# A four-stage encoder layer on one core: work moved across its three stage boundaries

## The chip, the core and the metric

The kernel runs on one NeuronCore of a Trainium2 chip. Its engines are TensorE (PE; its weight loads are listed apart as PEld), VectorE (DVE), ScalarE (ACT), GpSimd (POOL) and SyncE (SP, which here only issues transfers). They share a 128-partition on-chip memory (SBUF); PE writes to the accumulation memory (PSUM), and 16 DMA engines move data to and from the chip's main memory. The metric is the device time of one execution in microseconds (us), the median of the timed runs. Beside it stands one execution recorded by the hardware profiler.

## What is computed

One encoder layer over two sequences, of 1024 tokens (prompt) and 2048 tokens (sample), in float32, 1024 wide:

```python
h = rms_norm(x, norm_in)
q, k, v, z_attn, z_ssd, xbc, dt_f, dt_b = split(h @ w_in)
y_ssd  = ssd_branch(z_ssd, xbc, dt_f, dt_b, ...)   # centred conv on xbc, forward and backward
                                                   # chunked scans, D skip, silu(z) gate, rms_norm
y_attn = dilated_mixture(rotary(q), rotary(k), v) * silu(z_attn)   # windows 128, 512, 2048
                                                   # at dilations 1, 4, 16, 16 heads of 64
x = x + concat(y_ssd, y_attn) @ w_out
y = rms_norm(x, norm_f)
```

## The kernel before

The program has four stages. Each is one block: a function in which every engine has its own list of instructions in fixed order, tied by semaphores. At a block's end all five engines meet, and only then does any start the next block. An engine that still waits for a transfer at the end of its list holds all of them.

Each large product is done in three passes, high by high, high by low and low by high: a float32 matrix is split into a rounded part ("hi") and the rest ("lo"). For weights, a transfer brings a raw piece, ACT or POOL rounds it to hi, and POOL subtracts it from the raw piece to get lo. Only then can PE use it.

**Front** (`front_phase`): token-major columns (z_ssd, v), convolution channels and time steps, for three blocks of 1024 tokens, in units of 24 matmuls of 512 columns. It has 21 weight loads; POOL splits them ahead of PE, and has done the last one some 80 us ahead of the stage's end. At the end SP waits for all its stores.

**Late** (`late_phase`): 144 units, which compute q, k (with rotation by a table, `rope`) and z_attn channel by channel, from 72 weights of 128 columns in a ring of four slots. PE takes two units from each weight in each half of a block. Into these slots the scans are woven by hand: the backward scan takes one chunk of 128 tokens in each of the first 24 slots (POOL's `weigh`, PE's `add_back`, DVE's `back_step`), the forward scan five slots per chunk. Each chunk of the forward scan ends with `diagonal` on PE, `gated` on DVE (two products), `norm` on ACT (square with a sum, logarithm, exponential), `finish` on DVE (a scaling) and `store_y` on SP. For the last chunk all that stands after the last unit, and SP then waits for these stores.

**Attention** (`attention_phase`): 16 visits (a pair of heads of one sequence, the long one first), in steps of 128 queries, 48 steps a visit for the long sequence. At its start POOL clears the pads beside k and builds five masks, SP waits for the pads and loads q and k of visit 0 (eight transfers), then v. POOL gathers q and k by dilation for the later patterns of a visit (`set_all_apart`). Meanwhile the first half of w_out is fetched and split, a row block per visit (`OutWeights`).

**Output** (`output_phase`): 24 tiles of 128 tokens. Per tile: turn y_ssd on PE (`turn`, b = 0), round and subtract (`high` on ACT, `low_part` on DVE), merge the three patterns' results on DVE (`merge`, with an exponential on ACT in the middle), turn that (`turn`, b = 1), gate it (`gated`), round and subtract, and two products of 48 matmuls (`product`, b = 0 and 1) into one accumulator. Then come `residual`, `norm` and the store. In the loop the turn of the next tile's y_ssd stands between the two products of a tile, and the next tile's merge runs on DVE while PE multiplies. At the stage's start the second half of w_out is fetched by ACT through a ring of two raw row blocks, rounded by ACT and subtracted by POOL.

## Time and profile before

| | us |
|---|---|
| median of three timed runs (3748.42 to 3755.35) | 3749.71 |
| the profiled execution's own time | 3740.76 |
| its span | 3739.2 |
| its mean granted TensorE clock, share of full speed | 0.981 |
| PE busy, of the span | 3572.1 (96%) |
| DVE, ACT, POOL busy | 2067.0, 1443.2, 1505.7 |

The stages, from the engines' timelines (us from the span's start):

| boundary | last matmul ends | first instruction of the next stage | first matmul of the next stage |
|---|---|---|---|
| front to late | 1055.44 | 1058.73 | 1069.71 |
| late to attention | 2250.80 | 2262.14 | 2275.09 |
| attention to output | 3120.74 | 3124.28 | 3131.28 |
| output to the end | 3728.77 | | |

A timeline row gives start, duration, engine, source line, operation, the tiles written and read, and how many were merged. Behind it, in brackets, stands the idle time of that engine ahead of the row, with what ended it. A group of matmuls given as one row starts with its first and ends with its last. The product rows hold 8 matmuls, so six rows make one product.

### The profile page before, as it was taken

How to read it: one execution, taken by the hardware profiler on the slowest of the kernel's cores; microseconds unless marked ns; L12 is line 12 of the kernel's file. 1: busy time of each engine (PE TensorE's matmuls, PEld its weight loads, DVE VectorE, ACT ScalarE, POOL GpSimd, SP SyncE). 2: the span in 40 equal slices, each digit the busy share in tenths (PEclk: the TensorE clock that was granted, in tenths of full speed). 3: DMA queues.
4: the chain of work that ended last, by engine and by line, in shares of the span. 5: the costliest groups of instructions: out<-in, count | busy, mean ns of one | idle time of the engine just before them, and what ended most of it. 6: DMA issues, size and time to landing. Idle time of an engine off the chain costs nothing. (4 is left out here: it accounts for less than half of the span.)

```text
span 3739.2 us, 57842 instructions
## 1 busy us (share of the span) xinstructions
PE 3572.1 (96%) x20917; PEld 2806.4 (75%) x20917; DVE 2067.0 (55%) x4446; ACT 1443.2 (39%) x3718; POOL 1505.7 (40%) x1386
## 2 busy tenths in 40 slices
PE   6999999999988899999999997999999995999998
PEld 5887887887766577777777775777777774888887
DVE  2283065228435443554355435888888885555554
ACT  3123122312211034223432345878878884222222
POOL 4444444445245664676466643423423332000000
PEclk9999999999989999999999998999999997999999
DMA  4434343423245645444554335654643444444443
GB/s 163 172 102 141 124 134 101 135 83 96 72 161 192 202 138 191 136 147 137 163 183 130 126 116 140 155 131 120 155 115 111 137 127 153 155 156 156 156 157 102
DMA packets 366929, 520.82 MB, mean 139 GB/s; under 512 B 23308, under 2 KB 253268, under 8 KB 364628
## 3 DMA queue, kind: packets, MB, share of 16 engines
q1 hardware_dynamic: 330131, 402.15, 34.1%
q0 software_dynamic: 27072, 94.39, 8.6%
q10 hardware_dynamic: 9472, 20.97, 1.6%
q8 instruction: 152, 2.49, 0.3%
q14 instruction: 102, 0.83, 0.1%
HBM read 333.52 MB, written 183.89 MB: 138 GB/s over the span
## 5 line engine op out<-in xcount | busy, mean ns | idle before, releaser
L1816 ACT ACTIVATE attn_p_sb<-attn_p_sb,attn_o_sb 128x256 f32<-128x256 f32 (+1 forms) x1152 | 535.1, 466 | 183.3 <-DVE attn_o_sb L1850 177.9
L1850 DVE CUSTOM_DVE_ANT_0 attn_p_sb<-attn_s_ps,attn_mask 128x256 f32<-128x256 f32 (+1 forms) x1152 | 368.8, 376 | 43.7 <-PE attn_s_ps L1749 43.6
L1097 PE MATMUL late_out<-h_hi,late_w_hi 128*128 128x512 f32 x1152 | 339.4, 438 | 16.1 <-POOL late_w_lo L876 14.6
L1640 POOL COPY attn_q_apart<-attn_q 128x128 f32<-128x128 f32 (+2 forms) x256 | 136.4, 533 | 523.9 <-PE attn_s_ps L1749 517.8
L287 POOL TENSOR_TENSOR front_w_hi<-front_w_raw,one 128x1024 fp32r<-128x1024 f32 x80 | 152.8, 1910 | 473.4 <-PE front_out L582 468.9
L1097 PEld LDWEIGHTS late_out<-h_hi,late_w_hi 128*128 128x128 f32 x1152 | 221.1, 194 | 111.8 <-issue 56.3
L476 DVE SCALAR_TENSOR_TENSOR front_acc<-front_chan,front_consts,front_acc 128x1024 f32<-128x1024 f32 (+2 forms) x144 | 295.3, 2050 | 5.1
L1097 PE MATMUL late_out<-h_hi,late_w_lo 128*128 128x512 f32 x1152 | 287.1, 392 | 0.0
L1097 PE MATMUL late_out<-h_lo,late_w_hi 128*128 128x512 f32 x1152 | 284.5, 389 | 0.0
L1762 PE MATMUL attn_pt_ps<-ident,attn_p_sb 128*128 128x128 f32 x1920 | 278.7, 282 | 0.4 <-ACT attn_p_sb L1816 0.4
L876 POOL TENSOR_TENSOR late_w_lo<-late_w_raw,late_w_hi 128x512 fp32r<-128x512 f32 x144 | 191.6, 1331 | 204.5 <-ACT late_w_hi L1234 203.1
L1777 PE MATMUL attn_ot_ps<-attn_pt_sb,attn_v 128*64 128x128 f32 x3840 | 273.2, 280 | 0.0
L1762 PEld LDWEIGHTS attn_pt_ps<-ident,attn_p_sb 128*128 128x128 f32 x1920 | 204.2, 141 | 82.3 <-ACT attn_p_sb L1816 59.2
L470 DVE TENSOR_SCALAR front_acc<-front_chan,front_consts 128x1024 f32<-128x1024 f32 (+2 forms) x36 | 54.0, 1499 | 368.4 <-ACT front_chan L344 368.4
L1097 PEld LDWEIGHTS late_out<-h_hi,late_w_lo 128*128 128x128 f32 x1152 | 218.4, 190 | 46.6
L1361 DVE COPY_PREDICATED late_m<-masks,late_seg 128x512 f32<-128x512 uint32 x96 | 70.4, 733 | 325.3 <-ACT late_m L1248 325.3
L1097 PEld LDWEIGHTS late_out<-h_lo,late_w_hi 128*128 128x128 f32 x1152 | 216.3, 188 | 44.9
L1777 PEld LDWEIGHTS attn_ot_ps<-attn_pt_sb,attn_v 128*64 128x64 f32 x3840 | 203.7, 136 | 48.0 <-issue 48.0
L290 POOL TENSOR_TENSOR front_w_lo<-front_w_raw,front_w_hi 128x1024 fp32r<-128x1024 f32 x84 | 231.3, 2754 | 19.0 <-ACT front_w_hi L407 12.8
L1816 ACT ACTIVATION_READ_ACCUMULATOR attn_p_sb<-attn_p_sb,attn_o_sb 128x1 f32 x1152 | 217.1, 188 | 0.0
L582 PE MATMUL front_out<-front_w_hi,h_hi 128*128 128x512 f32 x768 | 198.8, 401 | 6.4 <-POOL front_w_lo L290 3.4
L582 PE MATMUL front_out<-front_w_lo,h_hi 128*128 128x512 f32 x768 | 192.7, 394 | 0.0
(218 smaller groups left out, 7090.3 us busy)
## 6 DMA issues: line engine op xcount, KB each, us to landing
front_w_raw<-w_in POOLq DMA_DIRECT2D x84, 512.0 KB, 4.2
output_parts<-s_o SPq DMA_DIRECT2D x24, 1584.0 KB, 6.6
late_w_raw<-w_in POOLq DMA_DIRECT2D x144, 256.0 KB, 3.8
s_o<-attn_o_sb SPq DMA_DIRECT2D x128, 264.0 KB, 3.0
late_xb<-s_xb SPq DMA_DIRECT2D x48, 640.0 KB, 6.1
s_zs<-front_stage SPq DMA_DIRECT2D x48, 256.0 KB, 2.2
s_v<-front_stage SPq DMA_DIRECT2D x48, 256.0 KB, 2.1
s_states<-late_state SPq DMA_DIRECT2D x24, 512.0 KB, 3.3
```

The lines of the kernel that those rows point to most:

```text
L287: nc.gpsimd.tensor_tensor(hi, raw, one.to_broadcast([P, 2, CW]), ALU.mult).then_inc(sem["w_split"], 1)
L290: nc.gpsimd.tensor_tensor(lo, raw, hi.bitcast(F32), ALU.subtract).then_inc(sem["w_split"], 1)
L476: nc.vector.scalar_tensor_tensor(a, chan[n % 2][:, k:k + conv.tokens], consts[:, at:at + 1], a, ALU.mult, ALU.add).then_inc(sem["tap_done" ...
L582: last = nc.tensor.matmul(out[u][0:DTW, :] if unit.kind == "dt" else out[u][:, :], lhs, rhs, start=first, stop=h is h_lo and k == KT - 1)
L876: nc.gpsimd.tensor_tensor(w_lo[w % ring][:, k, :], w_raw[:, piece, :, :], w_hi[w % ring][:, k, :].bitcast(F32), ALU.subtract).then_inc(sem ...
L1097: last = nc.tensor.matmul(out[u][:, :], w[s][:, k, :], h[:, k, half], start=first, stop=h is h_lo and k == KT - 1)
L1361: nc.vector.copy_predicated(m[:, 4 * q:4 * q + 4, :], before_diagonal.to_broadcast([P, 4, P]), seg[1][:, :].rearrange("p (h l) -> p h l", l=P)
L1640: nc.gpsimd.tensor_copy(dst[:, r * n:(r + 1) * n], src[:, at]).then_inc(sem["a_apart"][p - 1], 1)
L1762: last = nc.tensor.transpose(pt_ps[g % 2][:, h, k, :], p_sb[g % 4][:, h, k * P:(k + 1) * P], c["ident"][:, :])
L1777: last = nc.tensor.matmul(ot_ps[cut, g % 2, :], v[step.p][:, pattern.value_chunk(step.i, k), cut], pt_sb[g % 4][:, h, k, :], start=k == 0, ...
L1816: last = nc.scalar.activation(cut, cut, ACT.Exp, scale=-1.0, bias=o_sb[g // 4 % ring][:, g % 4, h, VW:OW], accum_out=o_sb[g // 4 % ring][: ...
L1850: last = nc.vector.tensor_tensor_reduce(out=p_sb[g % 4][:, h, 0:width], in0=s_ps[g % 2][h][:, 0:width], in1=mask[:, step.pattern.strip(ste ...
```

## The change

The stages stay as they are. Work moves across their boundaries, and the memory that this needs is shared among the stages by a new class, `Shared`.

- **Into the front stage:** the first two weights of the late stage are fetched and split by POOL there (`EARLY = 2`), once the front's own weights are split and the slot that they overlay is free. SP's wait for the front's stores moves to the first `load_gate` of the late stage, and to DVE's unit 1 for the buffer that is written again.
- **Into the late stage:** the masks (`mask_step`, eleven steps on POOL in forward slots; `odd_strip` on DVE), the pads of visit 0 (`first_pads`, POOL, slot 140) and the eight loads of visit 0's q and k (`load_pair`, SP, slot 140). `diagonal` and the square of the last chunk come ahead of the last unit.
- **Out of the late stage:** logarithm and exponential of the last chunk's norm go to ACT's start of attention, the scaling to DVE's first pair of steps, the store to SP behind the first v loads. SP's last waits in late are gone; POOL waits for those stores in attention (`second_pads`) after the gathers of visit 0, and then clears the pads of the second buffer, for which SP waits ahead of visit 1's loads.
- **Into attention:** y_ssd and the three parts of the first output tile are loaded in the last visit (`first_of_output`).
- **In the output stage:** the long sequence's tiles come first. Its first two tiles are taken out of the loop, with the order of their turns and products changed: both products with the first half of w_out, then both with the second. The raw rows of the second half of w_out have a place each, where the low parts then take their place, in four transfers of two row blocks; so the ring's waits are gone.

```diff
@@ front_phase, POOL, behind its last split
+            pool.wait_ge(sem["w_split"], 2 * loads * pieces)
+            for number in range(2 * EARLY):
+                pool.dma_start(late_raw(number), w_rows[:, 4 * (number % 2):4 * (number % 2) + 4, number // 2 * P:number // 2 * P + P]
+                               ).then_inc(sem["l_w_in"][number % 2], 16)
+            pool.wait_ge(sem["out_ready"], last_of_load[loads - 2] + 1)
...
+                nc.gpsimd.tensor_tensor(hi, late_raw(number), one.to_broadcast([P, KT // 2, P]), ALU.mult
+                                        ).then_inc(sem["l_w_high"], 1)
+                pool.wait_ge(sem["l_w_high"], number + 1)
+                nc.gpsimd.tensor_tensor(lo, late_raw(number), hi.bitcast(F32), ALU.subtract).then_inc(sem["l_w_low"], 1)
@@ front_phase, SP, end
             for u in range(2):
-                sp.wait_ge(sem["stored"][u], 16 * all_stores[u])
                 sp.wait_ge(sem["toks_stored"][u], 16 * 5 * BLOCKS)
@@ late_phase, POOL
-            fetch(0)
-            fetch(1)
-            split(0)
+            fetch(2 * EARLY)
+            fetch(2 * EARLY + 1)
             weigh(0)
-            split(1)
...
+                if part == 3 and 2 <= n < 2 + MASK_STEPS:
+                    mask_step(n - 2)
+                if slot == len(units) - 4:
+                    first_pads()
@@ late_phase, SP
+                if slot == len(units) - 4:
+
+                    sp.wait_ge(sem["a_pads_set"], 2)
+                    for u in range(2):
+                        sp.wait_ge(sem["l_stored"][u], 16 * (len(units) // 3))
+                    load_pair(sp, sem, scratch, shared, 1, 0, 0)
...
             store(units[-1])
-            store_y(NT - 1)
-            for u in range(2):
-                sp.wait_ge(sem["l_stored"][u], 16 * (len(units) // 2))
-            sp.wait_ge(sem["f_stored"], 16 * NT)
@@ late_phase, PE
                     scan(slot)
+                    if slot == len(units) - 1:
+                        diagonal(NT - 1)
                     multiply(unit)
-            diagonal(NT - 1)
@@ attention_phase, POOL, SP and DVE
+            def second_pads():
+
+                pool.wait_ge(sem["f_stored"], 16 * NT)
+                for u in range(2):
+                    pool.wait_ge(sem["l_stored"][u], 16 * len(late_units()) // 2)
                 for at in (0, REACH + SEQS[1]):
+                    nc.gpsimd.memset(k[1][:, at:at + REACH], 0.0).then_inc(sem["a_pads_set"], 1)
...
-            load_qk(0)
             for p in range(len(DILATIONS)):
                 load_v(0, p)
+            sp.wait_ge(sem["f_out"], NT)
...
+                if g == 0:
+
+                    dve.wait_ge(sem["f_norm_steps"], 3 * NT)
+                    nc.vector.scalar_tensor_tensor(normed, gated, shared.rinv[:, :], gain, ALU.mult, ALU.mult
+                                                   ).then_inc(sem["f_out"], 1)
@@ output_phase, PE
             def start():
                 turn(0, 0, 0, 0)
+                product(0, 0, 0, between=(1, 0, 1, 0))
+                turn(0, 0, 0, 1)
+                product(1, 1, 0)
+                product(0, 0, 1, between=(1, 0, 1, 1))
+                turn(2, 1, 0, 0)
+                product(1, 1, 1)
@@ output_phase, ACT
+            def high_of_weights(k):
+                act.wait_ge(sem["e_w_in"][k // 2 % 2], 16 * (k // 4 + 1))
+                nc.scalar.copy(w_hi[1][:, k, :], w_raw[:, k, :]).then_inc(sem["e_w_hi"], 1)
+                if k % 2 and k // 2 + 2 < half_k // 2:
+                    load_w(k // 2 + 2)
@@ output_phase, DVE
             def start():
+                low_part(0, 0)
                 merge(0, 0)
-                low_part(0, 0)
+                low_part(1, 0)
+                gated(0)
+                low_part(0, 1)
+                merge(1, 1)
+                gated(1)
+                low_part(1, 1)
+                residual(0, 0, 0)
+                dve.wait_ge(sem["e_gain_in"], 16)
+                norm(0, 0)
+                merge(2, 0)
+                low_part(2, 0)
+                residual(1, 0, 1)
+                norm(1, 1)
```

The order on three engines, before and after. First POOL, from the last split of the front stage into the late stage. The late weights are `late_w_raw`, `late_w_lo` before; after, the early ones pass through `front_w_raw` into `shared_rounded`, and `late_scaled` is the backward scan's `weigh`. Before:

```order
L287 TENSOR_TENSOR front_w_hi<-front_w_raw,one 128x1024
L290 TENSOR_TENSOR front_w_lo<-front_w_raw,front_w_hi 128x1024
L172 UNCONDITIONAL_BRANCH
L846 UNCONDITIONAL_BRANCH
L865 DMA late_w_raw<-w_in 128x4x128 x2
L876 TENSOR_TENSOR late_w_lo<-late_w_raw,late_w_hi 128x512
L865 DMA late_w_raw<-w_in 128x4x128
L876 TENSOR_TENSOR late_w_lo<-late_w_raw,late_w_hi 128x512
L865 DMA late_w_raw<-w_in 128x4x128
L888 TENSOR_TENSOR late_scaled<-late_xb,table 128x1024
```

After:

```order
L328 TENSOR_TENSOR front_w_lo<-front_w_raw,front_w_hi 128x1024
L345 DMA front_w_raw<-w_in 128x4x128 x4
L352 TENSOR_TENSOR shared_rounded<-front_w_raw,one 128x512
L355 TENSOR_TENSOR shared_rounded<-front_w_raw,shared_rounded 128x512
...
L209 UNCONDITIONAL_BRANCH
L913 UNCONDITIONAL_BRANCH
L932 DMA shared_space<-w_in 128x4x128
L932 DMA shared_first_lanes<-w_in 128x4x128
L955 TENSOR_TENSOR late_scaled<-late_xb,table 128x1024 x2
```

The split of weights 0 and 1 (four pairs of rows like L352 and L355, one shown) now stands ahead of the branch into the late stage, and `weigh` follows the two fetches for weight 2 at once.

Second SP, from the last chunk's slots into attention (`s_za` are the stores of z_attn units, `s_y_ssd` the y stores). Before:

```order
L1029 DMA s_y_ssd<-late_spare 128x1024
L1025 DMA late_gate<-s_zs 128x1024
L1035 DMA s_za<-late_stage 128x512 x5
L1029 DMA s_y_ssd<-late_spare 128x1024
L784 UNCONDITIONAL_BRANCH
L1663 UNCONDITIONAL_BRANCH
L1678 DMA attn_q<-s_q 32x2048 x4
L1678 DMA attn_k<-s_k 32x2048 x4
L1695 DMA attn_v<-s_v 128x17x128
```

After:

```order
L828 DMA shared_first_lanes<-s_q 32x2048 x4
L828 DMA shared_first_lanes<-s_k 32x2048 x4
L1128 DMA s_y_ssd<-late_spare 128x1024
L1124 DMA shared_space<-s_zs 128x1024
L1134 DMA s_za<-shared_space 128x512 x5
L854 UNCONDITIONAL_BRANCH
L1770 UNCONDITIONAL_BRANCH
L1793 DMA attn_v<-s_v 128x17x128
L1793 DMA attn_v<-s_v 128x5x128 x4
L1797 DMA attn_v<-s_v 128x16x128
L1824 DMA s_y_ssd<-shared_space 128x1024
```

The loads of q and k moved from behind the branch to ahead of the y store of chunk 22, and the last y store moved from ahead of the branch to behind the v loads.

Third PE, from the end of attention into the output stage. `out_weights` is the first half of w_out, `output_w` the second; each three rows of products are half of a product. Before:

```order
L2050 MATMUL output_tr<-ident,output_y_ssd 128x128 x8
L2032 UNCONDITIONAL_BRANCH
L2032 ISA
L2047 ISA
L2050 MATMUL output_tr<-ident,output_y_attn 128x128 x8
L2056 REGISTER_ALU
L2067 MATMUL output_out<-out_weights_hi,output_mix_hi 128x512 x8
L2067 MATMUL output_out<-out_weights_lo,output_mix_hi 128x512 x8
L2067 MATMUL output_out<-out_weights_hi,output_mix_lo 128x512 x8
```

After:

```order
L2190 MATMUL output_tr<-ident,shared_first_lanes 128x128 x8
L2198 MATMUL output_out<-out_weights_hi,output_mix_hi 128x512 x8
L2198 MATMUL output_out<-out_weights_lo,output_mix_hi 128x512 x8
L2198 MATMUL output_out<-out_weights_hi,output_mix_lo 128x512 x8
L2190 MATMUL output_tr<-ident,output_y_ssd 128x128 x8
L2198 MATMUL output_out<-out_weights_hi,output_mix_hi 128x512 x8
L2198 MATMUL output_out<-out_weights_lo,output_mix_hi 128x512 x8
L2198 MATMUL output_out<-out_weights_hi,output_mix_lo 128x512 x8
L2190 MATMUL output_tr<-ident,shared_space 128x128 x8
```

The first product stood behind the turn of the merged tile (`output_y_attn`); it now follows the turn of y_ssd, and the merged tile (in `shared_space`) is turned behind it.

## Rows read from the trace of the kernel before

**Rows 1.** Timeline of PE, start of the late stage: units 0, 1 and 2.
```profile
1069.71 2.07 PE L1097 MATMUL late_out<-h_hi,late_w_hi 128*128 128x512 f32 x4 [14.28 <-POOL late_w_lo L876]
...
1079.71 2.42 PE L1097 MATMUL late_out<-h_hi,late_w_hi 128*128 128x512 f32 x8
...
1086.91 2.42 PE L1097 MATMUL late_out<-h_hi,late_w_hi 128*128 128x512 f32 x8
```

**Rows 2.** Timeline of ACT, the last copy of the front stage.
```profile
1055.48 0.59 ACT L330 COPY front_stage<-front_out 128x512 f32<-128x512 f32 x1 [4.85 <-PE front_out L582]
```

**Rows 3.** DMA issues, 1040 to 1100 us: queue, count, KB each, median us to landing.
```profile
late_xb<-s_xb SPq DMA_DIRECT2D x5, 640.0 KB, 5.1
...
late_table<-rope SPq DMA_DIRECT2D x1, 1024.0 KB, 9.7
```

**Rows 4.** Timeline of DVE, first two backward steps of the late stage.
```profile
1078.66 1.29 DVE L1315 TENSOR_TENSOR late_a_turned<-late_out,late_table 128x512 f32<-128x512 f32 x2 [18.74 <-PE late_out L1097]
1079.87 4.12 DVE L1330 TENSOR_TENSOR late_state<-late_state,table 128x1024 f32<-128x1024 f32 x1
...
1088.23 1.21 DVE L1330 TENSOR_TENSOR late_state<-late_state,table 128x1024 f32<-128x1024 f32 x1
```

**Rows 5.** Timeline of PE, end of the late stage and start of attention.
```profile
2247.12 3.68 PE L1164 MATMUL late_work<-late_xb,late_m 128*128 128x64 f32 x32
2275.09 4.29 PE L1749 MATMUL attn_s_ps<-attn_k,attn_q 64*128 64x256 f32 x16 [24.30 <-DMA attn_k<-s_k]
...
2283.21 1.09 PE L1777 MATMUL attn_ot_ps<-attn_pt_sb,attn_v 128*64 128x128 f32 x16
```

**Rows 6.** Timelines of ACT, POOL and SP around the same boundary.
```profile
2254.58 1.28 ACT L1262 ACT_TABLE_LOAD   x1
...
2262.14 1.06 POOL L1614 MEMSET attn_k<- 128x256 f32 x4 [19.55 <-POOLq L784]
...
2259.03 0.33 SPq L1029 DMA_DIRECT2D s_y_ssd<-late_spare  x1
```

**Rows 7.** DMA issues, 2200 to 2300 us.
```profile
attn_v<-s_v SPq DMA_DIRECT2D x1, 1088.0 KB, 11.9
s_y_ssd<-late_spare SPq DMA_DIRECT2D x2, 512.0 KB, 2.8
```

**Rows 8.** Timeline of PE, end of attention and start of the output stage.
```profile
3120.12 0.62 PE L1788 MATMUL attn_o_ps<-ident,attn_ot_sb 128*128 128x128 f32 x2 [0.95 <-DVE attn_o_sb L1874]
...
3147.53 1.97 PE L2050 MATMUL output_tr<-ident,output_y_attn 128*128 128x128 f32 x8 [14.28 <-DVE output_y_attn L2181]
3149.15 2.90 PE L2067 MATMUL output_out<-out_weights_hi,output_mix_hi 128*128 128x512 f32 x8
...
3173.46 3.78 PE L2067 MATMUL output_out<-output_w_hi,output_mix_hi 128*128 128x512 f32 x8 [11.46 <-DVE output_mix_lo L2148]
```

**Rows 9.** Timeline of POOL, low halves of w_out's second half (eight in all).
```profile
3138.02 3.71 POOL L1977 TENSOR_TENSOR output_w_lo<-out_weights_raw,output_w_hi 128x1024 fp32r<-128x1024 f32 x1 [13.61 <-ACT output_w_hi L2126]
...
3147.84 2.37 POOL L1977 TENSOR_TENSOR output_w_lo<-out_weights_raw,output_w_hi 128x1024 fp32r<-128x1024 f32 x1 [1.53 <-ACT output_w_hi L2126]
```

**Rows 10.** Timeline of DVE, second tile's merge, first tile's residual and scaling.
```profile
3173.32 0.23 DVE L2162 TENSOR_REDUCE output_low<-output_parts 128x16 f32<-128x48 f32 x1
...
3180.58 1.23 DVE L2181 TENSOR_TENSOR output_y_attn<-output_parts,output_over 128x1024 f32<-128x1024 f32 x1
...
3186.98 1.22 DVE L2188 TENSOR_TENSOR output_x_t<-output_x_t,output_out 128x1024 f32<-128x1024 f32 x1 [4.04 <-PE output_out L2067]
...
3191.22 1.28 DVE L2195 SCALAR_TENSOR_TENSOR output_x_t<-output_x_t,output_rinv,output_gain 128x1024 f32<-128x1024 f32 x1
```

**Rows 11.** Chain that ended last, in order of time: start, us, what.
```profile
3186.87 0.87 PE output_tr L2050 x8
...
3706.95 21.82 PE output_out L2067 x96
```

**Rows 12.** Stretch of attention: length, busy us (count) by engine, clock, DMA share, GB/s.
```profile
2300.00:3100.00 800.00, 800.00 (x8236) 621.75 (x8235) 698.57 (x3018) 643.47 (x2473) 271.12 (x488) 1.00 0.49 129
```

381 lines of the change are left out of this document (239 added, 142 removed).

## The prediction

> **What bounds the kernel now.** The first view to read is TensorE's own timeline, with the idle time ahead of each row and what ended it. In the long stretches PE does not wait: from 2300 to 3100 us it is busy 800 of 800 us at granted clock 1.00 [rows 12]. So time is to be had only where the timeline breaks, and it breaks at the three stage boundaries: 14.28 us at the start of the late stage, for the first low half of a weight [rows 1]; 24.30 us at the start of attention, for k [rows 5]; and in the output stage 14.28 us for the first merged tile and 11.46 us for the first product with the second half of w_out [rows 8]. The next views are the other engines' timelines around each break, for the chain that must run between the last matmul of one stage and the first of the next. The chain of waits of the whole span sees only the last boundary, since everything after it is PE without a gap. I work against the profiled execution (span 3739.2 us, its own time 3740.76); the median of the timed runs, 3749.71, is 8.95 us longer, and I carry the saving over to it unchanged.
>
> **Front to late.** The front stage's last matmul ends at 1055.44, which is where ACT's last copy starts, for 0.59 us [rows 2]. Now SP waits for that tile's store to land, then the stages change, POOL fetches weight 0, ACT rounds it, POOL subtracts, and PE starts at 1069.71. After the change weights 0 and 1 are fetched and split on POOL inside the front stage. These are four more DMA issues and eight half-size vector instructions on an engine that has no other work from there to the end of that stage; nobody queues behind them, so I cost them at nothing (were PE still to wait for them, it would be the old 14 us). The wait for the store moves off SP's last position to SP's first gate load, twenty slots later, and to a DVE instruction of the second slot. PE can start at about 1057.0: copy to 1056.1, store issue 0.33 [rows 6], stage change about 0.5.
>
> Then it runs two slots of 7.20 us (1079.71 to 1086.91 [rows 1]) less what it must wait for. What is late next is the rope table: SP issues it at about 1057.2 and it took 9.7 us to land [rows 3], so DVE's first rotation, 1.29 us, ends near 1068.2. Behind it on DVE is the first state step, whose product took 4.12 us in this very place with POOL busy, and 1.21 one slot later [rows 4], and then an addition of 1.22 us (the residual of [rows 10] has its shape and reads PSUM too). The second state matmul group waits for that: 1073.5 with the first, 1070.6 with the second, when PE would itself arrive at 1071.1 (1057.0 and two slots of 7.20, less 1.3 for the last group, plus 1.0 that it waits for POOL's first product). POOL's own input, the first x tile, lands after 5.1 us [rows 3] and is not later than this chain. PE goes on to the third unit 1.3 us on: 1074.8 or 1072.4, against 1086.91. I take the 4.12, since it is the same instruction beside the same POOL work. **Term 1: 12 us saved** (9 to 14.5, the low end for a slow clock through the first unit).
>
> On that 4.12: the Trainium skill, SBUF — State Buffer, Who interferes with whom, says that a VectorE instruction with two SBUF inputs and a GpSimd instruction that reads SBUF exclude each other for the whole instruction. The trace agrees here, 4.12 against 1.21. What the rule does to the output stage is a rival below.
>
> **Late to attention.** PE's last work before is the diagonal group, ending at 2250.8 [rows 5]. Behind it came, one after the other, DVE's gated product, ACT's square, two table loads of 1.28 us (one is shown) with a small instruction each, DVE's last scaling, the y store, issued at 2259.03 and 2.8 us to land, and the next stage's first instruction at 2262.14 [rows 6, 7]. Then pads and masks on POOL, eight loads of q and k, and the first score at 2275.09. The change puts the diagonal ahead of the last unit, so DVE's two products and the square run under its 5.4 us of matmuls (the spacing of units, 4.85 + 0.59 in [rows 2]); it makes the masks in eleven forward slots on POOL; it issues the eight loads from SP in slot 140; and it moves logarithm, exponential, scaling and store into attention. PE's sum of work is the same, so it still ends at 2250.8; then a copy 0.6, a store issue 0.33, the change of stage 0.5: first score near 2252.5, **22.6 us earlier**.
>
> What is moved, queue by queue. SP: eight issues, at 0.33 us and a little more each, stand ahead of the y store of chunk 22 and wait for the pads, so for unit 139; that y store waits for DVE in the middle of the same slot anyway, so they fit, and if not, a few us of za stores slip, which no one needs before the output stage. POOL: the masks are one short instruction in each of eleven slots; the pads wait for unit 139 while nothing else is due. At attention's start ACT owes some 3 us (twice 1.28 and two small ones) before its first exponential, and DVE a scaling of 1.28 before its first copy. The old first outputs came 8.1 us after the first score, with a slow clock through the first sixteen matmuls, 4.29 us [rows 5]; ACT's debt now takes the place of those, and the first outputs come as long after the first score as before, within 1 us. SP's wait for all four pads now stands behind POOL's gathers for the first visit, with the second visit's loads and the first stores queued behind it; those loads are due only after the first visit's 48 steps, and the ring of five output buffers gives the stores 20 steps, so both are covered. **Term 2: 22.5 us saved** (18 to 24).
>
> **Attention to output.** The last attention matmul ends at 3120.74 [rows 8], the last store lands and the stage changes as before: first instruction near 3124.3 (the table of stages). From there (t = 0):
> - turn of the y tile, already in place, at the slow clock, ends 2.2; rounding 1.0, low half 1.2: the first product starts at 4.6 instead of 24.9 (3149.15).
> - a product is 10.91 (half of 21.82), a turn 0.87 [rows 11]; the first eight matmuls at 2.90 instead of 1.82 [rows 8] add 1.1. First product with the turn inside it to 17.5, turn 18.4, second tile's product 29.3.
> - the third product needs POOL's eight low halves. The first pair of raw rows, 1 MB, lands between 5.6 (twice the 2.8 of a 0.5 MB store) and 11.9 us (a 1.1 MB load of short rows [rows 7]); I take 8.3. A cast, 1.0, then two at 3.71 beside DVE and six at 2.37 [rows 9]: 30.9. PE waits 1.6 (0 to 5).
> - third product with a turn inside: 42.7, call it T; turn and fourth product: T + 11.8.
> - a new wait: the third tile's merge stands on DVE behind the residual and norm of the first, which need T. From rows: residual to the end of the scaling 5.6 us, then reduction to the merged tile 8.5 us [rows 10], plus its low half 1.2. PE is ready at T + 11.8 and goes on at T + 14.1, then waits 0.3 for the low half: 2.5 us once. After it DVE has its old slack.
> - 22 tiles of 2 x 11.78 less one turn: 517.5. End at 42.7 + 11.8 + 2.5 + 517.5 = 574.5, that is 3698.8, against 3728.77 [rows 11]. **Term 3: 30 us saved**, of which I keep 29 for the eight loads that now compete (20 to 32).
>
> The loads of y and parts in the last visit of attention are 2.1 MB behind one wait on SP, under 20 steps of work; cost nothing, or a late store at the end, a few us. The end of the span is the same instructions on the other sequence.
>
> Sum: 12 + 22.5 + 29 = 63.5. Span 3675.7; median 3749.7 - 63.5 = **3686 us**.
>
> **The rivals.**
> Slower: the clock. The gaps that go are the only rests of PE. If it were granted less over the whole span, every PE-bound microsecond stretches: the 63.5 us are gone when the mean falls from 0.981 to below 0.964, and a little more makes it slower, 3755 at 0.962. Against it stands 1.00 over 800 us without a rest [rows 12]. Chance 0.02.
> PE's entry is hidden: its first instruction in a stage has always stood behind 14 or 24 us of waiting [rows 1, 5], so the trace can't show that it could start 0.5 us after the change of stage, as DVE, POOL and SP do. If PE needs 3 us more at each of three boundaries: 3695. Chance 0.13. This is also the form in which the change would not do what it says.
> POOL comes last at the output's start: if POOL's eight low halves and DVE's merge exclude each other throughout, most of the merge's 8.5 us is added to POOL's chain, of which the 3.71 already hold 2.7: 5 us more, 3691. Chance 0.15. It is what the rule of the Trainium skill named above would give if no instruction slipped between; the rows show 3.71 against 2.37, so part of it.
> The values come late: nothing but v remains to be loaded at attention's start; if its first tile again takes 11.9 us [rows 7] where the first outputs are due after 8, they wait 4 us: 3690. Against it: it no longer stands behind 2 MB of q and k. Chance 0.10.
> As forecast, 3677 to 3694: 0.55. Not foreseen: 0.05.
>
> **How the numbers follow.** Low end of the sum 9 + 18 + 20 = 47, high end 14.5 + 24 + 32 = 70.5, two or three more with a fast clock throughout: 3702 to 3676. All rivals but the first lie inside. Faster by over 0.2% (7.5 us, about what a measurement here can tell from no change) 0.96, within it 0.01, slower 0.03.
>
> **What would show it.** Right: the gaps ahead of the first late matmul, the first score and the first turn of the output are under 2, under 2 and 3.5 to 4 us; PE waits 2 to 3 us for the third tile's merge; the rest of each stage keeps its length. Wrong: PE's first row later than the other engines' by some us; a late stage longer from its third unit to its end; a tile of the output's loop over 23.6 us; or a granted clock under 0.97.

## The result, and the profile after

The changed kernel takes 3709.36 us (median of 4 runs, 3705.13 to 3712.24) against 3749.54 before, a ratio of 0.9888 (95% interval 0.9872 to 0.9904): 40 us faster, where 63.5 were forecast, and outside the stated range, which ended at 3702. Its profiled execution took 3708.8 us, with a span of 3707.1.

All three gaps closed as forecast. TensorE's timeline at the boundaries; the columns are as in [rows 1, 5, 8]:

```profile
1062.17 1.97 PE L637 MATMUL front_out<-front_w_hi,h_lo 128*128 128x512 f32 x8
1065.82 3.98 PE L1198 MATMUL late_out<-h_hi,shared_rounded 128*128 128x512 f32 x16 [1.67 <-PEq L209]
1069.64 2.03 PE L1198 MATMUL late_out<-h_lo,shared_rounded 128*128 128x512 f32 x8
1073.16 1.98 PE L1207 MATMUL late_work<-late_scaled,late_xb 128*128 128x512 f32 x4 [1.49 <-POOL late_scaled L955]
...
2260.41 1.98 PE L1198 MATMUL late_out<-h_lo,late_w_hi 128*128 128x512 f32 x8
2263.97 1.13 PE L1861 MATMUL attn_s_ps<-shared_first_lanes 64*128 64x256 f32 x8 [1.58 <-PEq L854]
...
2272.38 1.09 PE L1889 MATMUL attn_ot_ps<-attn_pt_sb,attn_v 128*64 128x128 f32 x16
...
3110.55 0.41 PE L1900 MATMUL attn_o_ps<-ident,attn_ot_sb 128*128 128x128 f32 x2 [0.95 <-DVE attn_o_sb L1993]
3114.85 1.94 PE L2190 MATMUL output_tr<-ident,shared_first_lanes 128*128 128x128 f32 x8 [3.89 <-DVE credit L106]
3119.15 3.63 PE L2198 MATMUL output_out<-out_weights_hi,output_mix_hi 128*128 128x512 f32 x8 [2.36 <-DVE output_mix_lo L2315]
...
3149.22 3.26 PE L2198 MATMUL output_out<-output_w_hi,output_mix_hi 128*128 128x512 f32 x8 [3.56 <-POOL output_w_lo L2108]
3152.28 2.44 PE L2198 MATMUL output_out<-output_w_lo,output_mix_hi 128*128 128x512 f32 x8
...
3177.06 1.96 PE L2190 MATMUL output_tr<-ident,shared_space 128*128 128x128 f32 x8 [2.40 <-DVE shared_space L2349]
3178.67 2.95 PE L2198 MATMUL output_out<-out_weights_hi,output_mix_hi 128*128 128x512 f32 x8
...
3694.39 1.97 PE L2198 MATMUL output_out<-output_w_hi,output_mix_lo 128*128 128x512 f32 x8
```

The gap ahead of the late stage fell from 14.28 to 1.67 us, ahead of the first score from 24.30 to 1.58, ahead of the output's first turn from 10.5 to 3.89. A good part of what was gained there was given back inside the stages. The ledger of the two profiled executions, in us:

| piece | before | after | gained |
|---|---|---|---|
| front: first to last matmul | 1043.4 | 1052.2 | -8.8 |
| last front matmul to the late stage's third unit | 31.5 | 17.8 | 13.7 |
| third unit to the last late matmul | 1163.9 | 1180.5 | -16.6 |
| from there to the first product with v | 32.4 | 10.0 | 22.4 |
| from there to the last attention matmul | 837.5 | 838.6 | -1.1 |
| from there to the last product of the output | 608.0 | 585.4 | 22.6 |
| head and tail of the span | 22.5 | 22.7 | -0.2 |

The boundaries gave 58.7 us of the 63.5, and front and late lost 25. PE's busy sum shows it at once: the program's products are the same, but PE is busy 3593.9 us where it was 3572.1. The row of the profile page:

```profile
PE 3593.9 (97%) x20917; PEld 2807.0 (76%) x20917; DVE 2070.0 (56%) x4446; ACT 1438.5 (39%) x3713; POOL 1517.8 (41%) x1390
```

The clock isn't the cause: its mean is 0.988 (0.981 before), and it is 1.00 from 100 to 1000 us in both. A front unit (24 matmuls, three rows of eight) shows what is. Timeline of PE, first the kernel before, then the changed one, both at clock 1.00:

```profile
100.52 1.98 PE L582 MATMUL front_out<-front_w_hi,h_hi 128*128 128x512 f32 x8
102.33 1.98 PE L582 MATMUL front_out<-front_w_lo,h_hi 128*128 128x512 f32 x8
104.15 1.98 PE L582 MATMUL front_out<-front_w_hi,h_lo 128*128 128x512 f32 x8
105.96 1.98 PE L582 MATMUL front_out<-front_w_hi,h_hi 128*128 128x512 f32 x8
```

```profile
92.40 1.98 PE L637 MATMUL front_out<-front_w_hi,h_lo 128*128 128x512 f32 x8
94.21 2.04 PE L637 MATMUL front_out<-shared_rounded,h_hi 128*128 128x512 f32 x8
...
99.81 2.03 PE L637 MATMUL front_out<-shared_rounded,h_hi 128*128 128x512 f32 x8
101.68 2.01 PE L637 MATMUL front_out<-front_w_lo,h_hi 128*128 128x512 f32 x8
103.53 2.02 PE L637 MATMUL front_out<-shared_rounded,h_lo 128*128 128x512 f32 x8
105.39 2.03 PE L637 MATMUL front_out<-shared_rounded,h_hi 128*128 128x512 f32 x8
```

From start to start a unit takes 5.44 us before (105.96 - 100.52), and 5.58 after (105.39 - 99.81), but only where one of its tiles is `shared_rounded`. The rounded half of every second weight of the front lies there (80 of 168 units), and in the late stage both halves of two of the ring's four slots (72 of 144 units, 0.13 to 0.18 us each). No engine waits in them; each matmul is some 6 ns longer.

### The profile page after: what moved, and what is told of

The parts are those of the page before. It is cut to its first block and busy times, and to the rows that moved or that the text cites. A ratio compares the mean times of both kernels' runs of the same rounds, so it can differ in the third digit from the quotient of the medians.

```text
span 3707.1 us, 57799 instructions
## 1 busy us (share of the span) xinstructions
PE 3593.9 (97%) x20917; PEld 2807.0 (76%) x20917; DVE 2070.0 (56%) x4446; ACT 1438.5 (39%) x3713; POOL 1517.8 (41%) x1390
## 5 line engine op out<-in xcount | busy, mean ns | idle before, releaser
L1969 DVE CUSTOM_DVE_ANT_0 attn_p_sb<-attn_s_ps,shared_rows 128x256 f32<-128x256 f32 (+1 forms) x1152 | 368.8, 376 | 43.4 <-PE attn_s_ps L1861 41.3
L1198 PE MATMUL late_out<-h_hi,shared_rounded 128*128 128x512 f32 x1152 | 304.8, 417 | 1.7 <-PEq L209 1.7
L531 DVE SCALAR_TENSOR_TENSOR shared_space<-front_chan,front_consts,shared_space 128x1024 f32<-128x1024 f32 (+2 forms) x144 | 295.3, 2051 | 5.1
L1198 PEld LDWEIGHTS late_out<-h_hi,shared_rounded 128*128 128x128 f32 x1152 | 218.4, 191 | 76.9 <-issue 28.8
L325 POOL TENSOR_TENSOR front_w_hi<-front_w_raw,one 128x1024 fp32r<-128x1024 f32 x40 | 76.8, 1919 | 253.2 <-PE front_out L637 251.2
L1861 PE MATMUL attn_s_ps<-attn_k_apart,attn_q_apart 64*128 64x256 f32 (+1 forms) x1536 | 177.9, 350 | 0.0
L1981 DVE COPY attn_pt_sb<-attn_pt_ps 128x512 f32<-128x512 f32 (+1 forms) x288 | 171.9, 597 | 0.0
L1198 PE MATMUL late_out<-h_hi,late_w_hi 128*128 128x512 f32 x576 | 171.5, 441 | 0.0
L637 PEld LDWEIGHTS front_out<-front_w_lo,h_hi 128*128 128x128 f32 x768 | 146.1, 190 | 33.1
L325 POOL TENSOR_TENSOR shared_rounded<-front_w_raw,one 128x1024 fp32r<-128x1024 f32 x40 | 76.1, 1902 | 227.6 <-PE front_out L637 224.5
```

What stands on the lines that cost most here:

```text
L325: nc.gpsimd.tensor_tensor(hi, raw, one.to_broadcast([P, 2, CW]), ALU.mult).then_inc(sem["w_split"], 1)
L531: nc.vector.scalar_tensor_tensor(a, chan[n % 2][:, k:k + conv.tokens], consts[:, at:at + 1], a, ALU.mult, ALU.add).then_inc(sem["tap_done" ...
L637: last = nc.tensor.matmul(out[u][0:DTW, :] if unit.kind == "dt" else out[u][:, :], lhs, rhs, start=first, stop=h is h_lo and k == KT - 1)
L1198: last = nc.tensor.matmul(out[u][:, :], w[s][:, k, :], h[:, k, half], start=first, stop=h is h_lo and k == KT - 1)
L1861: last = nc.tensor.matmul(s_ps[g % 2][h][:, 0:width], pattern.columns(qs[rows, :], step.i, step.p), pattern.columns(ks[rows, :], step.i, s ...
L1969: last = nc.vector.tensor_tensor_reduce(out=p_sb[g % 4][:, h, 0:width], in0=s_ps[g % 2][h][:, 0:width], in1=mask[:, step.pattern.strip(ste ...
```

## Experiments: where the operands lie

In the kernel before, h and all front and late weights but those of the time steps lie a multiple of 4096 bytes apart within a partition. Now `shared_rounded` begins at byte 35776 and `h_hi` at 78944, and the other weights of 128 columns still lie at a multiple of 4096 from h. Each matmul has two operands in SBUF: the one that is loaded first (PEld), and the moving tile, which stands first behind a row's arrow. Theory A: a matmul is slower when these two differ in their place modulo some power of two. Theory B: the place or the traffic of the shared tile itself.

**padded**, the changed kernel, and **shifted**, the kernel before:

```diff
+            late.enter_context(nc.sbuf_tensor("pad", [P, 8], F32))
             h_hi, h_lo = (late.enter_context(nc.sbuf_tensor(name, [P, KT, BLOCK], F32R)) for name in ("h_hi", "h_lo"))
```

**split_phase**, the kernel before with that line behind `h_hi, h_lo`. **before_again** is the kernel before.

> The changed kernel with 32 bytes of unused memory ahead of h_hi, so that h and everything allocated behind it in front and late lie 32 bytes higher in a partition; nothing else is altered. In the changed kernel shared_rounded begins at byte 35776 (a multiple of 64) and h_hi at 78944 (32 above one); before the change h and all weights were 32 above one, and in the output stage all are at multiples of 64. Theory A (offset of the two operands): a matmul whose weight and whose moving tile differ in their place modulo 64 bytes takes longer, so the front units with shared_rounded go back from 5.59 to 5.44 us and the late ones lose their 0.13 to 0.18 us: front stage 8.7 us shorter, late stage about 9.7 us shorter, 3709 becomes about 3691. Theory B (the place itself, or what else is written there while PE reads): shared_rounded stays where it is, so nothing changes, 3709.

> The kernel before with 32 bytes of unused memory between h_lo and the first weight tile: h stays 32 bytes above a multiple of 64, all weights of front and late go to multiples of 64. No work is moved. Theory A (offset of the two operands): all 168 front units and all 144 late units take 0.12 to 0.17 us more, so the span grows by 39 to 48 us, from 3739 to about 3782, the output stage stays as it is. Theory B (place or traffic of shared_rounded): no change, 3739 to 3750.

> The kernel before with 32 bytes of unused memory ahead of h_hi: h and all weights of front and late now lie at multiples of 64 together. Theory A (only the difference between the two operands counts): no change, a front unit 5.44 us, span 3739 to 3750. A third theory, C (a weight at a multiple of 64 is slow by itself): 39 to 48 us longer, as in the run with weights alone shifted. Theory B: no change.

> The kernel before, unaltered, for a second trace of it. The three timed runs were 3748 to 3755 and the profiled one 3741. If the stages are steady from run to run, front ends at 1055, late lasts 1181 and the output stage ends 608 us after attention, each within 1 us, and the late stage's 15.5 us more after the change are all caused by it. If the late stage's small waits (scan state, shift matrices) fall differently in each run, its length differs by 3 to 10 us between two runs of this kernel, and that much of the 15.5 says nothing.

Split_phase (one run) took 3775.0 us, 25 to 30 above the kernel before in the same job (3750.4 median, 3744.7 for before_again): PE's work and order are the same, only weights and h are 32 bytes apart, and every front unit but the time steps' and every late unit is slow. It is less than the 39 to 48 forecast: the front ended 20 to 22 us later, but of the late stage's units, 0.14 each, its length shows no more than 13 us, within its scatter. Shifted (one run), with both at multiples of 64, took 3748.5, no change, so theories B and C fall. The front unit of split_phase is 5.60 us. The moving tile is a weight here and h in the late units; both lose:

```profile
102.75 2.03 PE L582 MATMUL front_out<-front_w_hi,h_lo 128*128 128x512 f32 x8
104.62 2.03 PE L582 MATMUL front_out<-front_w_hi,h_hi 128*128 128x512 f32 x8
106.48 2.03 PE L582 MATMUL front_out<-front_w_lo,h_hi 128*128 128x512 f32 x8
108.35 2.03 PE L582 MATMUL front_out<-front_w_hi,h_lo 128*128 128x512 f32 x8
```

Padded, forecast at 3691, took 3704.2 (3698.6 to 3728.0): A as I had put it, modulo 64 bytes, was wrong too. Its front unit on the shared tile is 5.52. Before_again shows the late stage's own scatter: 1187.9 us against 1181.1 (1193.0 in shifted), in its small waits for scan states and shift matrices, so some 6 of the ledger's 16.6 may be luck of the trace of before.

**offsets_a, offsets_b, offsets_c** put several distances into one run of the kernel before (3752.3, 3746.5 and 3743.4 us, one run each). In offsets_a (the others alike with other gaps):

```diff
+        for s in range(ring):
+            if s:
+                mem.sbuf(f"gap{s}", [P, (0, 8, 8, 16)[s]])
+            w_hi.append(mem.sbuf(f"w_hi{s}", [P, KT, P], F32R))
+            w_lo.append(mem.sbuf(f"w_lo{s}", [P, KT, P], F32R))
```

> The kernel before with gaps between the weight tiles: the four slots of the late ring lie 0, 32, 64 and 128 bytes off the place that h has modulo 4096, and the second of the front's two weight slots 512 bytes off. Padding h to the same place modulo 64 took only part of the loss away (front unit 5.51 after 5.59, late unit +0.15 after +0.16 us), so the offset that counts is finer in its kinds than a matter of 64 bytes. Theory A1 (anything but a common place modulo 128 costs): the late units on slots 1 and 2 take 0.13 to 0.17 us more, those on slots 0 and 3 and all front units nothing. Theory A2 (only a common place modulo a larger power of two is free): slot 3 and the front's second slot lose too. Theory A3 (only 32-byte steps count, the rest of the padded run's loss is something else): slot 1 alone loses.

> As the run before it, with 0, 96, 160 and 192 bytes for the four late slots and 1024 bytes for the front's second slot. Theory A1 (modulo 128): slots 1, 2 and 3 lose 0.13 to 0.17 us a unit, the front nothing. Theory A2: all of them lose, and the front's second slot. Theory A3 (odd multiples of 32): slots 1 and 2 lose, slot 3 and the front don't.

> The kernel before with gaps between weight tiles again: in the late ring slot 0 has no offset to h, slot 1 has its low half 32 bytes off and its high half at none, slots 2 and 3 are 32 bytes off with both halves; the front's second slot is 256 bytes off. In the earlier two, 512 and 1024 bytes cost the front nothing, and 128 bytes cost a late unit as much as 32. If each matmul pays for its own two operands: slot 1's high by high pass is as short as slot 0's and only the pass with the low half is longer, so its first two passes together take half of the 0.08 us that slots 2 and 3 lose. If neighbours pay too, they take more than half. If places must agree modulo 512, the front's second slot loses 0.07 us or more a unit; if modulo 256, nothing.

The first two passes of a late unit, from the start of the first row to the start of the third (median of 27 to 30 forward units of a slot), by the bytes that the slot's weights lie off h modulo 256:

| off by | 0 | 32 | 64 | 96 | 128 | 160 | 192 |
|---|---|---|---|---|---|---|---|
| us | 4.04 | 4.12 | 4.13 | 4.14 | 4.11 | 4.13 | 4.07 |

The front, with one of two slots off by 256, 512 or 1024 bytes, ended at 1053.8, 1054.3 and 1053.6 us (before_again 1053.6): no loss. So what counts for these weights of 128 columns is a common place modulo 256, among the distances tried; A1 (modulo 128) and A3 fall. In offsets_c, slot 1 with only its low half off took 4.10: the pass itself, and a little in the pass beside it. The Trainium skill, SBUF — State Buffer, Who interferes with whom, gives TensorE two read ports that are independent, one for the moving operand and one for the weight load. By that alone, the distance of the two should not matter; in these runs it does: with nothing else changed, a unit takes 5.60 us instead of 5.44. Whether the ports have to do with it, and why 256, no run shows.

**aligned** is the changed kernel with that one thing mended:

```diff
@@ class Shared
+        self.ssum, self.lg, self.rinv, self.odd, self.low_row, _ = (sbuf(name, 1) for name in ("ssum", "lg", "rinv", "odd", "low_row", "pad"))
+        self.masks = sbuf("masks", 4 * P)
         self.space = sbuf("space", LANES)
...
-        self.ssum, self.lg, self.rinv, self.odd = (sbuf(name, 1) for name in ("ssum", "lg", "rinv", "odd"))
@@ ahead of h_hi, h_lo
-            st["masks"] = late.enter_context(nc.sbuf_tensor("masks", [P, 4, P], F32))
-            st["low_row"] = late.enter_context(nc.sbuf_tensor("low_row", [P, 1], F32))
+            st["masks"] = shared.masks[:, :].rearrange("p (m n) -> p m n", n=P)
+            st["low_row"] = shared.low_row
```

> The changed kernel with its tiles laid out so that shared_rounded and h differ by a multiple of 4096 bytes: the small shared tiles and the scan masks are allocated ahead of the shared areas. No instruction is moved. All of theory A: front 8.7 us and late about 9.7 us shorter than in the changed kernel, front ends near 1054.5, late units on shared_rounded as long as the others, 3709 becomes about 3691 (3684 to 3696 with the late stage's own scatter of some 6 us). Theory B (place or traffic of shared_rounded, by now unlikely): no change.

It took 3691.43 us (4 runs, 3690.4 to 3692.4; ratio to before 0.9851, 0.9834 to 0.9867), 18 us less than the changed kernel and what was forecast. Its parts are not as forecast: in the trace the front is 12.7 us shorter for 8.7, and from the third unit to the last late matmul it is 3.4 for 9.7, where a collision stands that the last experiments show. Its front ends at 1051.5, the first two passes of a late unit take 4.04 on every slot again, and PE's busy sum is back at 3575.1. This is the main cause of the miss: 18.0 of its 23.3 us. The unit in its trace:

```profile
101.14 1.98 PE L638 MATMUL front_out<-shared_rounded,h_lo 128*128 128x512 f32 x8
102.95 1.98 PE L638 MATMUL front_out<-shared_rounded,h_hi 128*128 128x512 f32 x8
104.76 1.98 PE L638 MATMUL front_out<-front_w_lo,h_hi 128*128 128x512 f32 x8
106.58 1.98 PE L638 MATMUL front_out<-shared_rounded,h_lo 128*128 128x512 f32 x8
```

The time steps' weights don't follow this. They are 32 columns wide, so that the weights of successive matmuls lie 128 bytes apart: eight of these matmuls take 1.85 us in aligned, where they begin at h's place modulo 256, and 1.81 in the changed kernel, where they begin 96 bytes off. These are 6 units of the front; why they differ is open.

## Experiments: the second boundary

**qk_late**, on aligned: the eight loads back to the start of attention.

```diff
@@ late_phase, SP, slot 140
...
-                    load_pair(sp, sem, scratch, shared, 1, 0, 0)
@@ attention_phase, SP
...
+            load_pair(sp, sem, scratch, shared, 1, 0, 0)
             for p in range(len(DILATIONS)):
                 load_v(0, p)
```

> The kernel of the run named aligned, with the eight loads of q and k of visit 0 issued at the start of attention again, ahead of v, and not in slot 140 of the late stage; masks, pads and the last chunk's tail stay moved. If the loads alone carry half of the second term: the gap ahead of the first score grows from 1.6 to about 11 us (eight issues at 0.4 and a landing of 5 to 8, from the change of stage), 9 to 10 us more in all. If masks and pads were what the stage waited for and the loads were covered, the gap stays under 3 us.

The gap grew to 13.39 us and the time to 3703.4 (one run), 12 more than aligned:

```profile
2244.53 1.97 PE L1193 MATMUL late_out<-h_lo,late_w_hi 128*128 128x512 f32 x8
2259.90 2.08 PE L1860 MATMUL attn_s_ps<-shared_first_lanes 64*128 64x256 f32 x8 [13.39 <-DMA shared_first_lanes<-s_k]
```

So the loads carry 11.8 of the second term's 22.4 us; the rest goes, by difference, to masks, pads and the last chunk's tail, and wasn't split further.

## Experiments: waits of the output's start

**two_halves**, on the changed kernel: VectorE makes the last two low halves (GpSimd's loop ends at `half_k - 2`).

```diff
                 low_part(0, 1)
+                for k in range(half_k - 2, half_k):
+                    dve.wait_ge(sem["e_w_hi"], k + 1)
+                    nc.vector.tensor_tensor(w_lo[1][:, k, :], w_raw[:, k, :], w_hi[1][:, k, :].bitcast(F32),
+                                            ALU.subtract).then_inc(sem["e_w_split"], 1)
                 merge(1, 1)
```

> The changed kernel, with the last two of the eight low halves of the second half of w_out made by VectorE ahead of its second merge, instead of by GpSimd beside it. If GpSimd's chain is what the third product waits for, and the two engines slow each other, the wait of 3.56 us goes, and with it the slow clock of the two groups of matmuls behind it (3.26 and 2.44 instead of 1.98): the output stage, 585.4 us from the last attention matmul to the last product, becomes 580 to 581. If the wait comes from the transfers or ScalarE's rounding, which ends at 3139.8, GpSimd's chain isn't shortened by more than 1 us, and it stays at 584 to 585. If VectorE's second merge then comes late instead, a wait for its tile of 1 to 3 us appears inside the third product and takes half of it back.

The whole, one run, took 3708.2 us; its output stage (last attention matmul to last product) took 580.8 us instead of 585.4. The wait of 3.56 us was GpSimd's chain, which ran beside VectorE's merges; rows of the changed kernel, then of two_halves:

```profile
3129.41 19.66 POOL L2108 TENSOR_TENSOR output_w_lo<-output_w_raw,output_w_hi 128x1024 fp32r<-128x1024 f32 x6 [0.55 <-ACT output_w_hi L2273]
```

```profile
3133.73 11.68 POOL L2108 TENSOR_TENSOR output_w_lo<-output_w_raw,output_w_hi 128x1024 fp32r<-128x1024 f32 x4 [0.71 <-ACT output_w_hi L2273]
```

That is 3.28 us each (19.66 / 6), not the 2.37 on which I had put six of the eight [rows 9].

**merge_first**, on the changed kernel, and **aligned_all**, which is aligned with this and the two halves:

```diff
+                merge(2, 0)
+                low_part(2, 0)
                 residual(0, 0, 0)
                 dve.wait_ge(sem["e_gain_in"], 16)
                 norm(0, 0)
-                merge(2, 0)
-                low_part(2, 0)
...
```

> The changed kernel, with the third tile's merge and low part ahead of the first tile's residual and norm on VectorE, and its exponential and rounding ahead of that norm on ScalarE. The wait of 2.40 us before the third tile's turn goes. If it costs once: the output stage from the last attention matmul to the last product 583.0 instead of 585.4 us. If it costs again in the clock behind it (the turn 1.96 instead of 1.03, eight matmuls 2.95 instead of 2.08): 580.8 to 581. If the merge is not ready because its input lands late, the wait stays in part.

> The kernel of the run named aligned (3691.4 us), with two more changes in the output stage's start: the third tile's merge ahead of the first tile's residual and norm, and two low halves of w_out's second half made by VectorE. In the trace of two_halves the output stage fell from 585.4 to 580.8 us, as forecast. If each wait there costs itself and again as much in the slow clock behind it, the third tile's merge gives 4.6 us more (2.40 of wait, 1.1 in the turn behind it, 1.1 in the first eight matmuls): the stage takes 575 to 576 us and the whole 3682 (3677 to 3687). If only the waits count, 582 to 578 and 3685.

Both missed. The wait for the merge went, but the output stage took 587.0 and 585.9 us (584.3 in aligned), merge_first as a whole 3716.6 us (one run), and aligned_all 3694.1 us, no less than aligned. PE now waits for the fourth tile's y; in merge_first:

```profile
3194.61 1.76 PE L2190 MATMUL output_tr<-ident,output_y_ssd 128*128 128x128 f32 x8 [3.37 <-DMA output_y_ssd<-s_y_ssd]
3196.94 3.78 PE L2198 MATMUL output_out<-output_w_hi,output_mix_hi 128*128 128x512 f32 x8 [0.57 <-DVE output_mix_lo L2315]
```

SP's row of the same run shows why: that load stands behind the one of x, which waits until the first tile is stored, and its norm now comes later.

```profile
3159.57 0.38 SPq L2132 DMA_DIRECT2D shared_first_lanes<-s_o  x1
3185.78 0.34 SPq L2136 DMA_DIRECT2D shared_space<-x_sample  x1
3186.38 0.37 SPq L2139 DMA_DIRECT2D output_gate<-s_za  x1
3187.04 0.35 SPq L2127 DMA_DIRECT2D output_y_ssd<-s_y_ssd  x1
```

**halves_aligned** is aligned with the two halves alone. **x_last** is gate_wait (next section) with merge_first and SP's loads of x behind the others:

```diff
-                        sp.wait_ge(sem["e_stored"][u], 16 * (first // 2 + i))
-                        load_x(rows, i, u)
                         sp.wait_ge(sem["e_split"], 2 * n + 2)
                         load_gate(at)
+                    for u in range(2):
+                        sp.wait_ge(sem["e_stored"][u], 16 * (first // 2 + i))
+                        load_x(rows, i, u)
```

> The kernel of the run named aligned with two low halves on VectorE alone. On the changed kernel's layout they took the output stage from 585.4 to 580.8 us; the same here is 3691.4 less 4.6, 3687 (3684 to 3691 with the late stage's scatter). If the two engines' chains meet otherwise, 3691.

> The kernel of gate_wait, with the third tile's merge first again, and with SyncE's loads of x for two tiles behind the loads of y, parts and gate of both. In the run merge_first the wait for the merge, 2.4 us, was only exchanged for one of 3.4 to 5.4 us for the fourth tile's y, whose load stands on SyncE behind the wait for the first tile's store. If that order is the cause, both waits go: the output stage 575 to 577 us, and the whole 4.6 us below gate_wait. If y is late for its own transfer, it stays where merge_first was: 5 us above gate_wait.

Halves_aligned took 3684.7 us (3683.7 to 3689.7, ratio 0.9827, 0.9813 to 0.9842), as forecast. In x_last the output stage took 576.8 us, as forecast: SP's order was the cause. Its total, 3683.3 (3683.2 to 3684.6), isn't below gate_wait, where 4.6 less was forecast; in its trace the late stage was 8 us longer, which covers the gain.

What a wait costs behind itself isn't fixed. Behind the merge's wait of 2.40 us the changed kernel's granted clock was 0.51 in the turn, so close to the lower of its two levels (1.2 of 2.4 GHz), and 0.65 in the next eight matmuls, 1.8 us lost. In aligned the same wait stands behind the same work, and the clock after it is 1.00:

```profile
3161.93 1.09 PE L2191 MATMUL output_tr<-ident,shared_space 128*128 128x128 f32 x8 [2.40 <-DVE shared_space L2350]
3162.98 2.12 PE L2199 MATMUL output_out<-out_weights_hi,output_mix_hi 128*128 128x512 f32 x8
```

In two_halves (a wait of 2.38) the turn took 1.09 and the eight matmuls 3.43. No run shows what decides it.

## Experiments: a collision in the late stage

From the start of slot 46 to that of slot 52 the late stage took 49.4 to 50.5 us in six of seven traces with the old order, and 56.6 to 58.6 in eight of nine with the new one (52.5 in the changed kernel's own trace). PE waits there for the gated product of chunk 4. In the trace of aligned, VectorE first, then GpSimd:

```profile
1486.83 4.90 DVE L1530 TENSOR_TENSOR shared_space<-shared_space 128x1024 f32<-128x1024 f32 x1
```

```profile
1486.87 1.91 POOL L977 TENSOR_TENSOR late_scaled<-late_xb,table 128x1024 f32<-128x1024 f32 x1
1488.73 1.90 POOL L967 TENSOR_TENSOR late_state<-late_state,table 128x1024 f32<-128x1024 f32 x1
```

The exceptions matter. The changed kernel's own trace doesn't have this (first row below, GpSimd 0.8 us behind), so the ledger's 16.6 us hold none of it; the seventh trace with the old order, shifted, has it (second row; 56.8 us):

```profile
1499.59 1.23 DVE L1529 TENSOR_TENSOR shared_space<-shared_space 128x1024 f32<-128x1024 f32 x1
```

```profile
1498.18 5.39 DVE L1423 TENSOR_TENSOR late_gate<-late_y,late_gate 128x1024 f32<-128x1024 f32 x1
```

**gate_wait**, on aligned with the two halves, in GpSimd's `scale_x`; **masks_late**, on aligned, in GpSimd's slots:

```diff
                     pool.wait_ge(sem["f_added"], 2 * n)
+                    pool.wait_ge(sem["f_y_steps"], 2 * n)
```

```diff
-                if part == 3 and 2 <= n < 2 + MASK_STEPS:
-                    mask_step(n - 2)
+                if part == 3 and (n == 2 or 12 <= n < 11 + MASK_STEPS):
+                    mask_step(0 if n == 2 else n - 11)
```

> The kernel of the run named aligned, with the two low halves on VectorE, and one wait more on GpSimd: the scaling of a chunk's x waits until VectorE has multiplied the chunk before by its gate. In 6 of the 7 traces with the changed order that product took 4.9 us instead of 1.23 in slot 49, because GpSimd's two scalings started with it, and slots 46 to 52 took 57 us where they take 50 with the old order. If this collision is what lengthens them: 50 to 52 us, the late stage 6 us shorter than in the traces without this wait, 3691 less 4.6 for the two halves less 6: 3681. If the product is late anyway, by the weight piece that lands late ahead of it, no more than the 3.7 us of the product itself are gained: 3683. If GpSimd, held back in every chunk, makes TensorE wait elsewhere: 3687 or more.

> The kernel of the run named aligned, with ten of the eleven mask steps on GpSimd moved from forward chunks 3 to 12 to chunks 12 to 21, so that none stands in slots 46 to 52. If the mask step ahead of them delays GpSimd's fetch of the weight piece that lands late there, slots 46 to 52 take 50 us, as with the old order. If not, 57.

Gate_wait took 3681.55 us (5 runs, 3680.0 to 3687.6; ratio 0.9821, 0.9806 to 0.9836), the lowest median of the study. Slots 46 to 52 took 52.5 us, as in the changed kernel's trace and 2 more than with the old order, and the product 1.23 with GpSimd behind it:

```profile
1485.64 1.23 DVE L1531 TENSOR_TENSOR shared_space<-shared_space 128x1024 f32<-128x1024 f32 x1
```

```profile
1487.05 1.89 POOL L978 TENSOR_TENSOR late_scaled<-late_xb,table 128x1024 f32<-128x1024 f32 x1 [1.39 <-DVE shared_space L1531]
```

The collision is shown: with GpSimd held back, the product takes 1.23. The Trainium skill, SBUF — State Buffer, Who interferes with whom, says that a VectorE instruction with two SBUF inputs and a GpSimd instruction that reads SBUF exclude each other; the prediction cited it, and I hadn't applied it to this stage. These rows agree with the exclusion. Which of the two is held doesn't go by the start of their rows: VectorE's starts 0.04 us ahead in aligned, 0.53 in shifted, and is the one held. Against halves_aligned the median is 3.1 us lower, of 6 forecast, and the two runs' ranges overlap. Masks_late (3696.7 us, one run) left 58.6 us: the mask steps don't bring it about. What makes VectorE's product so late there that the two meet stays open. In the trace, ACT's copy for the scan stands behind the rounding of a weight piece that lands late, and I changed nothing that tells more.

## Why the prediction was wrong, point by point

**The premise that failed** is one of the prediction's unpriced sentences, "PE's sum of work is the same", and "the rest of each stage keeps its length" behind it. The count of matmuls stayed, their duration didn't: the front lost 8.8 us and the late stage 16.6. By rows, 80 front units at 0.14 and 72 late units at 0.15 make 22 us for the distance of the operands, and the rest of the loss is within the late stage's scatter; aligned gave 18.0 of it back in the median, with a late stage that had the collision (56.8 us in slots 46 to 52, against 52.5 in the changed kernel's trace). The diff showed the shared tiles, and I costed what moved in time and nothing that moved in memory. Without this the result would have been 3691.4, within the range and 5 above the forecast.

**Term 1**, forecast 12, measured 13.7. PE's start was right (1.67 us after the last front matmul). What came late next was GpSimd's first scaled x, 1.49 us; the state product that I took at 4.12 ran in 1.22, and the second state group didn't wait.

**Term 2**, forecast 22.5, measured 22.4. The first products came 8.4 us after the first score, as before (8.1). The 11.8 of qk_late are the loads' share.

**Term 3**, forecast 30 and kept at 29, measured 22.6. The first product stood at 4.6 us from the stage's first instruction, as forecast, and the merge's wait at 2.40 for 2.5. Mis-sized were: the first product and the second tile's start, 1.8 us longer (eight matmuls in 3.63, and 0.53 for the merged tile); GpSimd's chain, a wait of 3.56 for 1.6; and the clock behind each wait, which I had counted at the stage's start alone: 1.7 us in the product behind GpSimd's wait (3.26 and 2.44 for rows of 1.98) and 1.8 behind the merge's (the turn 1.96 for 1.03, eight matmuls 2.95). These make 7.3. The granted clock was 0.59 and 0.81 in the two rows behind GpSimd's wait; with what stood behind them, the two waits cost 1.5 and 1.75 times their length in this trace; in aligned the second cost its own length alone.

**The rivals.** PE's entry is not late (1.67 and 1.58 us, and 3.89 at the output, where 3.5 to 4 was forecast), v is not waited for, the clock's mean rose. GpSimd last at the output's start came true for the chain itself: the eight low halves took 26.5 us (6.83 and 19.66) for 21.6, the rival's 5 more, but they began 1.9 us earlier than forecast and PE came 1.8 later, so PE waited 2 of the 5. The slower side didn't come (its 3755 at a clock of 0.962 should read 3757, from PE's 3572 busy us). None of them was the main cause of the miss.

**Base.** The saving was carried to the median unchanged. The profiled runs differ by 32.1 us in their spans and the medians by 40.2; the trace of before has the shortest late stage of all traces with the old order, and the scatter there, 6 us and more, is as large as a boundary's detail. That the miss is 23 us and not 31 is luck of that trace.

## What to carry to other kernels

When tiles move in memory, compare the start of both operands of every matmul that reads them, modulo 256 bytes, and see in PE's rows whether a group of the same shape still takes as long: a busy sum that grows at equal clock and equal work points to it. Price a new wait on PE with and without slow rows behind it, and before moving an instruction to remove a wait, follow every queue that its result releases (here a norm, a store, a load of x, a load of y). A closed gap is worth only what the stage behind it keeps.

## What the runs showed of the hardware

Weights 32 to 160 bytes off the moving tile modulo 256 made a matmul of 128x128 by 512 columns some 6 ns longer (a unit of 24: 5.44 to 5.60 us); 192 bytes cost a third as much in the two passes measured (0.03 against 0.09 us); 256, 512, 1024 and multiples of 4096 cost nothing. Weights of 32 columns did not follow this (1.85 us for eight matmuls at h's place, 1.81 at 96 bytes off). A wait of 2.4 us on PE was followed by rows at a granted clock of 0.51 and 0.65 in one trace, and at 1.00 in another. A VectorE product with two SBUF inputs that started 0.04 us ahead of GpSimd's was held through both of GpSimd's instructions: 4.90 us instead of 1.23.
